# Attention scores of a two-block transformer: the products with the keys' low parts from 64 rows to 128 rows

## The diff under test

The product with the keys' low parts takes all 128 rows of `proj_r[:, 4 + 3h]`. Its queries are a new buffer, `a_query_padded` (2 slots for alternating units, 2 maps, 128 queries): the queries' high part in the half of map m, zeros in the other half. The zeros are written by VectorE once per layer (`clear_padding`), the other halves by ScalarE with two copies of 64 x 128 per unit (`pad_scalar`), one step before the unit is scored. The high and the low product of each piece now follow each other, in one order for all pieces, and the wait of TensorE on its own third product is gone. TensorE waits for the two copies instead. The new buffer lies at the address of `f_cw`, which is used earlier in a layer.

```diff
+        self.a_qz = self.place("a_query_padded", [P, 2, 2, P], F32R, at=self.top)
         self.f_cw = self.place("f_cw", [P, 2, 2, P])
...
     else:
         tensor.wait_ge(n.exped, 2 * at)
-
-
-    *pieces, last = SCORE_PIECES[j >= TX // P]
-
-    def view(piece):
-        _, bank, column, b, w = piece
-        return k.ps[:, bank, column:column + w], slice(first + b, first + b + w)
-
-    def high(piece, start):
-        out, keys = view(piece)
-        return tensor.matmul(out, k.a_q[piece[0]][:, cut], k.a_khi[piece[0]][:, keys], start=start, stop=not start)
-
-    def low(piece, start):
-        out, keys = view(piece)
-        own = HALVES[piece[0]]
-        return tensor.matmul(out, k.a_q[piece[0]][own, cut], k.proj_r[own, 4 + 3 * h, keys], start=start, stop=not start)
-    for piece in pieces:
-        high(piece, True)
-    for i, piece in enumerate(reversed(pieces)):
-        done = low(piece, False)
-        if i == 0:
-            done.then_inc(n.scored_third, 1)
-            k.score_thirds += 1
-    tensor.wait_ge(n.scored_third, k.score_thirds)
-    low(last, True)
-    high(last, False).then_inc(n.scored, 1)
+    tensor.wait_ge(n.a_padded, 2 * at + 2)
+
+    for m, bank, column, b, w in SCORE_PIECES[j >= TX // P]:
+        out, keys = k.ps[:, bank, column:column + w], slice(first + b, first + b + w)
+        tensor.matmul(out, k.a_q[m][:, cut], k.a_khi[m][:, keys], start=True, stop=False)
+        last = tensor.matmul(out, k.a_qz[:, at % 2, m, :], k.proj_r[:, 4 + 3 * h, keys], start=False, stop=True)
+    last.then_inc(n.scored, 1)
...
             prepare_scalar(k, l, h, r)
+        for h, j in scored_at(l, s + 1):
+            pad_scalar(k, l, h, j)
         norm_heads_scalar(k, l, s)
...
+def pad_scalar(k, l, h, j):
+
+    n, scalar, at = k.sem, k.nc.scalar, unit(l, h, j)
+    if h == j == 0:
+        scalar.wait_ge(n.a_cleared, l + 1)
+    if j == 0:
+        scalar.wait_ge(n.a_prepared_a, 4 * (HEADS * l + h + 1))
+    if j >= 2 or h and at >= 2:
+        scalar.wait_ge(n.scored, at - 1)
+    for m in (0, 1):
+        scalar.activation(k.a_qz[HALVES[m], at % 2, m, :], k.a_q[m][HALVES[m], j * P:(j + 1) * P], ACT.Copy).then_inc(
+            n.a_padded, 1)
+
+
+def clear_padding(k, l):
+    n, vector = k.sem, k.nc.vector
+    vector.wait_ge(n.f_product, (4, 6)[l])
+    for m in (0, 1):
+        other = HALVES[1 - m]
+        last = vector.tensor_scalar(k.a_qz[other, :, m, :], k.squares[other, 0:2, :], 0.0, None, ALU.mult)
+        if m == 0:
+            settle_vector(k, last)
+    last.then_inc(n.a_cleared, 1)
...
             combine_vector(k, l, h, j)
+        if s == 25:
+            clear_padding(k, l)
```

More of the change, by code:

```diff
@@ L170 @@
     gate_curved
-    a_prepared_a a_prepared_v a_prepared_g scored_third scored biased exped p_combined p_turned p_moved headed head_stored
+    a_prepared_a a_prepared_v a_prepared_g a_cleared a_padded scored biased exped p_combined p_turned p_moved headed head_stored
     head_squared head_summed head_varied head_rooted head_inverted head_spread head_scaled
@@ L208, in __init__ @@
         self.mod_landed = (s.mod_landed0, s.mod_landed1)
-        self.vector_steps = self.scalar_steps = self.score_thirds = 0
+        self.vector_steps = self.scalar_steps = 0
         self.col, self.columns = VECTOR_PLACES
```

## The computation

```python
def diff_attend(q, k, v, lam):
    s = jnp.einsum('bhmqd,bhmkd->bhmqk', q, k).astype(jnp.float32) * (QK_DIM ** -0.5)
    p = jax.nn.softmax(s, axis=-1)
    p = p[:, :, 0] - lam * p[:, :, 1]
    return jnp.einsum('bhqk,bhkd->bhqd', p.astype(v.dtype), v)
```

## The kernel as it stood

| | |
|---|---|
| Time, median of 3 runs | 2300.73 us (2299.49 to 2301.54) |
| The profiled execution | 2297.4 us, span 2296.1 us |
| Busy share of the span | PE 93%, PEld 76%, DVE 58%, POOL 37%, ACT 35% |
| Chain that ended last, by engine | PE 82%, DVE 5%, ACT 4%, issue 4%, POOL 2%, DMA 2% |
| Two lines of the chain | PE L1022 1%, PE L1027 1% |
| Window 170 to 340 us (first layer's projections and attention) | PE busy 153.04, ACT 93.99, DVE 112.05, POOL 40.71 us of 170; granted clock 0.96 |
| Window 650 to 820 us (second layer's) | PE busy 156.44, ACT 96.56, DVE 108.85, POOL 57.32 us of 170; granted clock 0.96 |

### Its profile

How to read it: one execution, slowest core, us unless ns; L and a number is a source line. 1 busy time by engine, 2 the same in 40 slices (tenths; PEclk the granted TensorE clock), 3 DMA queues, 4 the chain that set the end, 5 groups by cost and what they waited for, 6 DMA issues and landing times.

```text
span 2296.1 us, 26017 instructions
## 1 busy us (share of the span) xinstructions
PE 2141.6 (93%) x10528; PEld 1747.0 (76%) x10528; DVE 1342.7 (58%) x1575; ACT 800.6 (35%) x1130; POOL 854.4 (37%) x458
## 2 busy tenths in 40 slices
PE   6899989996999887899998999999999998999998
PEld 1677777874777765788887888887788887888886
DVE  5566668474555744476366861876486366741545
ACT  2345655313465541423333322322423333322321
POOL 0331223333323433432334544544442334444442
PEclk9999999998999998999999999999999999999999
DMA  7322212133322224433223542542443223442332
GB/s 271 119 67 71 65 56 65 41 98 110 92 73 75 83 65 143 147 120 110 83 80 93 167 139 82 175 143 77 147 129 119 80 80 94 141 125 86 99 106 81
DMA packets 313446, 240.88 MB, mean 105 GB/s; under 512 B 6768, under 2 KB 289520, under 8 KB 312688
## 3 DMA queue, kind: packets, MB, share of 16 engines
q1 hardware_dynamic: 294176, 169.48, 25.2%
q0 software_dynamic: 18432, 67.12, 8.5%
q10 hardware_dynamic: 720, 2.62, 0.3%
HBM read 237.10 MB, written 2.10 MB: 104 GB/s over the span
## 4 chain that ended last, share of the span: by engine, by line
PE 82%; DVE 5%; ACT 4%; issue 4%; POOL 2%; DMA 2%; SPq 0%; DVEq 0%; ACTq 0%; POOLq 0%
PE ps L516 64%; PE ps L1930 2%; PE ps L1022 1%; PE ps L1054 1%; PE ps L1662 1%; PE ps L908 1%; PE ps L1027 1%; ACT a_p L1282 1%; POOL w_lo_first L499 1%; POOL w_lo_second L499 1%; PE ps L959 1%; PE ps L1065 1%; DMA first_mod<-in_w_mod_first 1%; PE ps L1911 1%; DVE attention_stats L1458 1%
## 5 line engine op out<-in xcount | busy, mean ns | idle before, releaser
L499 POOL TENSOR_TENSOR w_lo_second<-w_raw_second,w_hi_second 128x1024 fp32r<-128x1024 f32 (+1 forms) x200 | 516.2, 2582 | 703.7 <-ACT w_hi_second L493 703.5
L516 PE MATMUL ps<-h_second_hi,w_hi_second 128*128 128x512 f32 x1216 | 491.2, 404 | 29.2 <-POOL w_lo_second L499 18.3
L516 PE MATMUL ps<-h_second_lo,w_hi_second 128*128 128x512 f32 x1216 | 479.3, 394 | 0.0
L516 PE MATMUL ps<-h_second_hi,w_lo_second 128*128 128x512 f32 x1216 | 478.8, 394 | 0.0
L493 ACT ACTIVATE w_hi_second<-w_raw_second 128x1024 fp32r<-128x1024 f32 (+1 forms) x200 | 221.3, 1106 | 377.6 <-PE ps L516 356.2
L516 PEld LDWEIGHTS ps<-h_second_hi,w_hi_second 128*128 128x128 f32 x1216 | 231.8, 191 | 82.0 <-POOL w_lo_second L499 20.8
L499 POOL TENSOR_TENSOR w_lo_first<-w_raw_first,w_hi_first 128x1024 fp32r<-128x1024 f32 x64 | 163.7, 2558 | 310.7 <-ACT w_hi_first L493 309.8
L516 PEld LDWEIGHTS ps<-h_second_hi,w_lo_second 128*128 128x128 f32 x1216 | 231.9, 191 | 50.1
L516 PEld LDWEIGHTS ps<-h_second_lo,w_hi_second 128*128 128x128 f32 x1216 | 232.1, 191 | 48.3 <-issue 1.9
L516 PE MATMUL ps<-h_hi,w_hi_first 128*128 128x512 f32 (+1 forms) x640 | 248.9, 389 | 20.3 <-POOL w_lo_first L499 11.5
L516 PE MATMUL ps<-h_hi,w_lo_first 128*128 128x512 f32 (+1 forms) x640 | 228.6, 357 | 0.0
(11 more groups left out here) (274 smaller groups left out, 3471.4 us busy)
## 6 DMA issues: line engine op xcount, KB each, us to landing
w_raw_second<-in_w_in SPq DMA_DIRECT2D x64, 512.0 KB, 5.6
w_raw_first<-in_w_in SPq DMA_DIRECT2D x48, 512.0 KB, 3.9
mod_w_mixer<-in_ada_w_turned POOLq DMA_DIRECT2D x46, 512.0 KB, 5.0
w_raw_second<-in_w_gate SPq DMA_DIRECT2D x44, 512.0 KB, 4.5
w_raw_second<-in_w_val SPq DMA_DIRECT2D x44, 512.0 KB, 3.9
w_raw_second<-in_w_down SPq DMA_DIRECT2D x32, 704.0 KB, 4.8
mod_w_ffn<-in_ada_w_turned POOLq DMA_DIRECT2D x32, 512.0 KB, 5.0
mod_w_in<-in_w_mod_turned POOLq DMA_DIRECT2D x28, 512.0 KB, 3.9
```

The lines of the kernel that those rows point to most:

```text
L499: k.nc.gpsimd.tensor_tensor(lo, raw, hi.bitcast(F32), ALU.subtract).then_inc(k.sem.weight_split, 1)
L516: last = tensor.matmul(k.ps[:, bank, 0:count], w[:, cut], x[q][:, first:first + count], start=(q == 0 and n == 0), stop=(q == t.k - 1 and ...
```

## Measured

The edit hardly moved the run time (-0.2%).

The changed kernel took 2297.65 us, the median of 20 runs, against 2301.49 us for the kernel before, also of 20; the ratio is 0.998 with a 95% interval of 0.9972 to 0.9988. So the change made the kernel faster by about 4 us, where the prediction's sum had 12 (17.1 gained, 5 given back). One of the 20 runs of the changed kernel took 2740.19 us, at a mean granted clock of 0.739, and the ratio leaves it out as a slow run. In a second set, on one chip (12 runs against 23), it was 2297.19 against 2301.93 us, ratio 0.9975 (0.9965 to 0.9986).

What follows compares the result with a forecast made beforehand. The prediction took TensorE to bound the kernel in the scoring steps of the first block's attention. From 2300.7 us it took 17.1 us for shorter units and added 5 us of waits: 2288.6 us, predicted as 2288, range 2279 to 2298.

Steps and rivals of the forecast that it cites:

- the prediction's sum: Whole kernel: 2300.7 us less 17.1 gained in the scoring units plus 5 of TensorE waits makes 2288.6 us.
- TensorE bounds this stretch: Scoring steps of the first block's attention: TensorE carries 82% of the chain, so time lost in a unit is lost at the end.
- The gain is 17.1 us: Scoring units: 128-row products in pairs remove the surplus, 32 full units x 0.34 + 8 context units x 0.78 us.
- the floor of the prediction: Full scoring unit: 8 products at the pace of projection products, 4 x 0.23 + 4 x 0.12 = 1.40 us.
- The copies give ScalarE at most 22 us more: ScalarE before the units: 80 added copies at 0.28 us each, at most 0.56 us before each unit.
- A quarter of it, 5 us, comes back as waits: TensorE at the scoring units: about 5 us of ScalarE's 22 us of copies returns as waits, an estimate.
- the danger: ScalarE's order: copies stand behind work waiting for the step just before the unit; where ScalarE is behind, evacuations come later.
- The strongest other way: Copies late before all 40 units: 22 us of waits against 17.1 gained, about 2306 us; slower by over 0.2% had chance 0.06.

## Looking back

### Why the measured gain was less than half of the predicted one

The main cause of the small gain is that the padded queries are made too late. ScalarE's two copies stood one step ahead of each unit, behind ScalarE work that is itself bound to that step, and TensorE waited for them in 9 of 40 places, 6.5 us in all. Putting them one step earlier, with the same work for ScalarE, took the kernel from 2297.19 to 2290.76 us; without them (the padded queries then hold zeros alone) it took 2285.47 us, against 2301.93 us before the change. The copies alone, with the old products, cost 6.9 us (2308.87 us).

The prediction had counted 5 us for such waits, so its own largest error lies elsewhere. The step that failed is the size of the gain in the units: it put 17.1 us, and the units became 12.9 us shorter. Behind that come the waits (5 us put, 6.4 found) and the granted clock, which it left out (about 0.8 us on average).

To put the sum together at one clock: among the 23 runs of the kernel before, which had mean granted clocks of 0.963 to 0.969, a line through time and clock falls by 1.49 us for each 0.001. Against that line at their own clocks, the kernel without copies is 12.7 us faster, the one with earlier copies 10.7, the changed kernel 6.3, and the copies alone are 5.8 us slower. The first of these is the least certain, since three of the six clocks without copies (0.970, 0.970 and 0.972) lie above all that the line was drawn through. In means over the runs:

| | us |
|---|---|
| shorter units (12.9 by the trace, 12.7 without copies at the same clock) | -12.7 |
| copies (6.6 more ahead of the units by the trace) | +6.4 |
| the clock: the changed kernel's 12 runs had a mean of 0.9666, the 23 of before 0.9671 | +0.8 |
| difference of the means on this chip (that of the medians is -4.7) | -5.5 |

Point by point:

- *TensorE bounds this stretch, so time saved in a unit is saved at the end.* Right: 12.9 us less in the units and 12.7 us less in the time at the same clock, once nothing else is in the way.
- *The gain is 17.1 us: 0.34 us for each of 32 full units and 0.78 for each of 8 context units.* This is the step that failed. The direction held, but the size was too large by 4.2 us. Of the 24 full units that half clock touched in neither trace, 20 gained 0.24 to 0.30 us; the eight others come to 1.4 us together, by an estimate that takes half of their time at half clock off. A context unit went from 1.26 to 0.55, by 0.71. The 0.34 us is the surplus of one unit, the one at 206.89 us, over the pace inside a row of projection products. About 0.09 of it belongs to what stands ahead of the unit and not to the change of row count: behind the short product that it follows, its first product of 512 columns is followed by the next only after 0.32 instead of 0.23 us, before as after the change. A unit that directly follows a projection product does not pay this. It took 1.65 us before (716.27 to 717.92) and 1.40 after (712.82 to 714.22), which is the floor of the prediction, and its gain is 0.25 us too. In a context unit the entry is 0.07 us of the 0.78. Timeline of TensorE before:

```profile
716.04 0.39 PE L516 MATMUL ps<-h_hi,w_lo_first 128*128 128x512 f32 x1
716.27 0.74 PE L1022 MATMUL ps<-a_khi,a_q 128*128 128x512 f32 x3
...
717.92 0.40 PE L516 MATMUL ps<-h_hi,w_hi_first 128*128 128x512 f32 x1
```

and in the changed kernel

```profile
712.59 0.39 PE L518 MATMUL ps<-h_hi,w_lo_first 128*128 128x512 f32 x1
712.82 0.39 PE L1018 MATMUL ps<-a_khi,a_q 128*128 128x512 f32 x1
713.05 0.40 PE L1019 MATMUL ps<-proj_rounded,a_query_padded 128*128 128x512 f32 x1
...
714.22 0.39 PE L518 MATMUL ps<-h_hi,w_hi_first 128*128 128x512 f32 x1
```

- The other four of the 24 gained 0.09 to 0.17 us. In three of them TensorE waited for the copies where the unit had directly followed a projection product before, so the copies cost them the 0.08 us of entry on top of the wait; with earlier copies these three gained 0.24 to 0.26 us as well. How the saved 0.25 us divides between the changes of row count and the wait of TensorE on its own product, both of which the change removes, no run separates.
- *The copies give ScalarE at most 22 us more, 0.56 us ahead of a unit.* Near: 24.5 us, and 0.63 us a pair. They are dear for 128 columns: 304 ns each, more than the 278 ns of the 128 x 128 copy that the figure came from, though they have half the rows.
- *A quarter of it, 5 us, comes back as waits.* Near, too: 6.4 us. But the share was a guess, so that it came close is luck, and it is not a matter of ScalarE's time: the same 24 us of copies one step earlier left 2.0 us of the 6.4 (12.7 - 10.7), and with six runs of each kernel even these are hardly clear of noise. Most of the cost is their place. The prediction named the danger, copies behind work that waits for the step before, and didn't read it from a timeline; at 809 us the profile before shows four pieces of ScalarE work from 808.88 us on that the unit did not need and the copies would have to follow.
- *The strongest other way, 0.56 us late before every unit, 22 us.* It came about in 9 of 40 places, with 0.7 us on average and up to 2.2 us. In the others the trace shows no wait for the copies.
- Left out of the sum was the granted clock. It moved the mean time by 0.8 us here, and two executions of one kernel by more: 2299.9 us at 0.964 and 2294.7 us at 0.969.

Of the 12.1 us forecast (17.1 - 5), 5.5 were measured on this chip in means. The missing 6.6 us are 4.2 us in the units, 1.4 us in the waits, and 0.8 us of clock; the 0.2 left is the difference between the 12.9 and the 12.7. Between the medians 0.8 us more is missing, which is a matter of how the runs scatter. What makes the clock of the kernel without copies higher (0.970 on average) than that of the one with earlier copies (0.967), while both have hardly a wait left ahead of the units, isn't settled: it is worth 4 us of the 6.0 between their means, and no run took it apart. The zeros in the queries of the former are one difference that was not tested.

### What to carry to other kernels

When a change gives an engine on the critical path a new input from an engine that is mostly idle, look up the place of the new work in that engine's own order, not its busy share: what stands ahead of it there, and whether that waits for the same step. If its inputs are ready early, issue it a step earlier; here that was worth 6.4 us of the 11.7 between the changed kernel and the one without copies, or 4.4 of 6.4 at the same clock. And when you take the surplus of a group of instructions over a floor, look at several groups with different work ahead of them: part of the surplus can belong to the entry, which the change doesn't touch.

### What the runs showed of the hardware

In the kernel before, a 64-row product does not simply follow a 128-row one. This is the weight loads' side of the full unit at 206.89 us before, then TensorE's products in a narrow window of it:

```profile
206.86 0.54 PEld L1022 LDWEIGHTS ps<-a_khi,a_q 128*128 128x128 f32 x3
207.65 0.62 PEld L1027 LDWEIGHTS ps<-proj_rounded,a_q 64*128 64x128 f32 x4 [0.25 <-issue]
208.40 0.19 PEld L1022 LDWEIGHTS ps<-a_khi,a_q 128*128 128x128 f32 x1
```

```profile
207.44 0.28 PE L1022 MATMUL ps<-a_khi,a_q 128*128 128x256 f32 x1
207.65 0.61 PE L1027 MATMUL ps<-proj_rounded,a_q 64*128 64x256 f32 x3
```

At both changes, from 128 rows to 64 at 207.65 and back at 208.40, the weight load starts together with its own product instead of ahead of it, and the 256-column product ahead of the first of them lasts 0.21 us to the next start (207.44 to 207.65) instead of 0.12. At the second, where TensorE has also waited for a product of its own, it is 0.31 us (208.09 to 208.40). In the changed kernel the loads run a product ahead: that of the product at 209.65 us starts at 209.42. The Trainium skill, "TensorE: Matmul & The Clock Gate", section "Step-by-step: what each phase is for", says that weight loads are pulled ahead of products in flight where the row groups don't conflict or the load goes to the background buffer; the trace fits it in the changed kernel, and shows no such pull at the changes of row count.

Part of that is made good by something else: the first two 64-row products lie in different halves of the rows and start 4 ns apart (207.650 and 207.654 us in the record), and three of them, of 256 + 512 + 512 columns, have been issued by the next start, in 208.09 - 207.65 = 0.44 us, where at the projections' pace, one after the other, they would need 0.12 + 0.23 + 0.23 = 0.58. The change gives this overlap up, and is still faster per unit by 0.25 us.
